# A transformer trunk in fp32r halves: squares on ScalarE, later panels, and a fifth seven-product pair in each second column pair

## The chip, the cores and the metric

One Trainium2 chip, one NeuronCore. The metric is the device time of one execution in microseconds; the kernel before took 2037.56 us, the median of three runs (2037.42 to 2037.96).

## The reference

Two layers over 256 frames of width 2048, in fp32. Each layer: RMS norm, one projection to 4352 columns, three groups of attention heads (A, B, C), an output projection added to x, and then the MLP, which the change touches:

```
x  = x + mixed @ w_out[l]
h2 = rmsnorm(x, norm2_g[l])
x  = x + jnp.square(jax.nn.relu(h2 @ w_up[l])) @ w_down[l]     # 2048 -> 8192 -> 2048
```

## The kernel before, in words

**Halves.** Every matrix product is made from fp32r halves. A weight block is split into w_hi (a cast on ScalarE, line 940) and w_lo (raw minus w_hi, on VectorE, line 1180). The tokens are split alike. A product is then three matmuls: hi by hi, lo by hi, hi by lo. Weights come in units of 128 x 1024 through a ring of 8 raw slots; w_hi and w_lo have 4 slots each, so unit u + 4 is split while unit u is multiplied. TensorE counts finished units in `unit_done`, ScalarE waits for it before it casts into a slot, VectorE waits for the cast. A few units get their w_lo in another way: ScalarE negates the raw weights, and a DMA of POOL's queue adds them up (`SUMMED_UNITS`; for the MLP `lo_own`).

**The MLP.** w_up is done in 16 chunks of 512 columns (`up_unit`, lines 635 and 638), w_down in turns of 16 blocks of 128 rows. Up and down alternate: three turns of [down-pair stretch, then four up chunks] in each layer, and a last half turn with plain rows behind it. A turn's down stretch has two column pairs, d = 0 and d = 1, each of 1024 output columns. In each column pair the 16 row blocks are taken as 8 pairs, kp = 0 to 7, two units each: block a and block b, four blocks apart.

**Plain and seven-product pairs.** A plain pair makes, for each of its two units, four quarters (2 row halves x 2 column halves) of three matmuls of 512 columns: 24 (lines 678, 681). A pair with kp in `SEVEN` = (1, 3, 5, 7) is a 2 x 2 block product with seven products (a Winograd form): 21 matmuls (`seven_products`, lines 645 to 649 and 728 to 732). It needs sums of blocks on both sides:

- of tokens, `s_raw` with halves s_hi, s_lo. Made once in a turn by `token_sums`, `s_hi` and `token_lo` from the fresh activations in `mlp_t`, and kept for both column pairs;
- of weights, `t_raw` (three sums of 128 x 512). VectorE makes two of them in `first_sums` (lines 1200, 1201; the second one changes a raw slot in place, so ScalarE's w_hi of that block waits for `t1_ready`), the others at lines 1184 and 1178. ScalarE casts t_hi (line 945), VectorE subtracts t_lo (line 1190). t_raw, t_hi and t_lo exist once: the next sums wait for `t_lo_ready`, the next t_hi for `sevens_done`.

Four of the seven-product sums run in PSUM banks 0 to 3; after d = 0 VectorE takes them out (`take_totals`, lines 1229 and 1231) behind the second w_lo of d = 1's first seven-product pair. Banks 4 to 7 start from x and go back to x (ScalarE, lines 970 and 979); at the end of d = 0 these are eight moves in a row.

**An up chunk's way to h.** After its eight units ScalarE and VectorE take the halves out of PSUM (lines 1105, 1560). A step later VectorE makes relu(v) * v (line 1566), then multiplies by `row_scale`, the row's 1/(mean square + eps) (line 1568). ScalarE casts h_hi (line 1110), VectorE subtracts h_lo (line 1581).

**The MLP's row norm.** VectorE sums the squares (line 1313), and two more small operations of it, the last a reciprocal (lines 1318, 1319), give 1/(mean square + eps); POOL makes the first norm's root with `rsqrt` (lines 1682, 1683). Row scales on VectorE and tiny matmuls spread the second norm's values over the partitions.

**Panels.** At the end of layer 0 the new x is transposed for the next layer on TensorE (line 743, `use_t`), read out by VectorE (line 1294), cast by ScalarE (992) and subtracted by VectorE (1306). Five of these panels lie in the last half turn, at steps DOWN3 + 21, 23, 25, 27 and 29. They wait for `x_summed`, the end of `add_totals` (line 1238), and share one bank.

**Order.** Every engine runs its own list, written out by step: at step s the engine's part of `mlp` first splits unit s + 4 (`split_hi`, `split_lo`), then does what the step's place in the turn calls for. Nothing on an engine overtakes.

Of the kernel before, what the change touches and what calls it, by code (L numbers as in the profile page):

```python
# [78 lines left out]
SEVENS = (LOOPS * 2 + 1) * len(SEVEN)  # L79
# [6 lines left out]
SUMMED_PAIR = [LOOP0 + LOOP_UNITS * i + 16 * d + m for i in range(LOOPS) for d in range(2) for m in (0, 8)]  # L86
# [30 lines left out]
for _n in range(4):  # L117
    T_USE[DOWN3 + 21 + 2 * _n] = ("x1", _n)
# [66 lines left out]
def encoder(nc, x_in, norm1_g, w_in, a_qnorm_g, a_knorm_g, a_rel_bias, b_qnorm_g, b_knorm_g, b_sinks, c_qnorm_g,  # L185
            c_knorm_g, c_lambda_q1, c_lambda_k1, c_lambda_q2, c_lambda_k2, c_subln_g, w_out, norm2_g, w_up, w_down,
            consts, out):
    with ExitStack() as ctx:
# [13 lines left out]
        w_lo = sb("w_lo", [P, AHEAD, 2, CW], F32R)  # L202
        head_in = sb("head_in", [P, RT * CW])
# [94 lines left out]
        row_total = sem("row_total")  # L298
        c_summed = sem("c_summed")
# [23 lines left out]
        x_summed = sem("x_summed")  # L323
        x_banked, x_back = sem("x_banked"), sem("x_back")
# [125 lines left out]
        def sevens_after(pl, d):  # L450

            return pl.l * SEVENS + (2 * pl.i + d + 1) * len(SEVEN)

# [31 lines left out]
        def _(sp):  # L485
# [104 lines left out]
        def _(pe):  # L590
# [72 lines left out]
            def pair_steps(pl, s, d, m):  # L663
                kp, half = m // 2, m % 2
# [3 lines left out]
                if kp in SEVEN:  # L668
# [15 lines left out]
            def seven_products(pl, s, d, kp, a, b):  # L684

                i, first, last = SEVEN.index(kp), kp == SEVEN[0], kp == KPS - 1
                _, number = seven_at(pl, s)
                if d == 0:
                    pe.wait_ge(s_done, pl.l * 2 * TURNS + 2 * pl.i + kp // 4 + 1)
                if first and d == 0:  # L690
                    pe.wait_ge(evicted[0], pl.evictions(18))
                swap = last or first and d == 1

                def s_tile(n):
                    return [t[:, i, n, :] for t in (s_hi, s_lo)]
# [237 lines left out]
        def _(act):  # L933
            def split_hi(pl, u, cols=CW):
                act.wait_ge(raw_loaded[u % RAWS], pl.at(16 * UNITS // RAWS, 16 * (u // RAWS + 1), 16 * LOOP_UNITS // RAWS))
                act.wait_ge(unit_done, pl.unit(u + 1))
                seven = seven_at(pl, u)
# [3 lines left out]
                if seven is not None and seven[0] == 1:  # L941
                    act.wait_ge(t_raw_ready, seven[1] + 1)
                    if seven[1]:
                        act.wait_ge(sevens_done, seven[1])
                    act.copy(t_hi[:, :, :], t_raw[:, :, :]).then_inc(t_hi_ready, 1)  # L945
# [155 lines left out]
            def activations(pl, s, part, c, k, n):  # L1101
# [9 lines left out]
                made = sums_made(pl, s, part, c, k, 2)  # L1111
                if made is not None:
# [3 lines left out]
                    act.copy(s_hi[:, where, :, :], s_raw[:, 0:nb, :, :]).then_inc(s_hi_ready, 1)  # L1116

# [44 lines left out]
        def _(dve):  # L1162
# [8 lines left out]
            def split_lo(pl, u, cols=CW):  # L1171
                after = seven_at(pl, u + 1)
                if after is not None and after[0] == 0:
                    first_sums(pl, u + 1)
                seven = seven_at(pl, u)
                if seven is not None and seven[0] == 0:
# [4 lines left out]
                                  w_hi[:, u % AHEAD, :, 0:cols].bitcast(F32), ALU.subtract).then_inc(split_done, 1)  # L1181
                if after is not None and after[0] == 0:
# [595 lines left out]
```

## Time and profile before

| | |
|---|---|
| median of the runs | 2037.56 us |
| profiled execution, its own time | 2036.9 us |
| its span (first to last instruction) | 2035.1 us |
| TensorE busy | 2028.2 us, 10602 matmuls |
| VectorE busy | 1517.8 us |
| ScalarE busy | 1161.0 us |
| POOL busy | 228.0 us |
| data moved | 411.36 MB, mean 202 GB/s |

Matmuls overlap: one of 512 columns is shown with some 0.39 us, but the next one starts 0.227 us later. Times in timelines count from the span's start, so an idle moment of TensorE is seen in the distance between two starts.

### The profile page before, as it was taken

How to read it: one execution, taken by the hardware profiler on the slowest of the kernel's cores; microseconds unless marked ns; L12 is line 12 of the kernel's file. 1: busy time of each engine (PE TensorE's matmuls, PEld its weight loads, DVE VectorE, ACT ScalarE, POOL GpSimd, SP SyncE). 2: the span in 40 equal slices, each digit the busy share in tenths (PEclk: the TensorE clock that was granted, in tenths of full speed). 3: DMA queues.
4: the chain of work that ended last, by engine and by line, in shares of the span. 5: the costliest groups of instructions: out<-in, count | busy, mean ns of one | idle time of the engine just before them, and what ended most of it. 6: DMA issues, size and time to landing. Idle time of an engine off the chain costs nothing.

```text
span 2035.1 us, 27169 instructions
## 1 busy us (share of the span) xinstructions
PE 2028.2 (100%) x10602; PEld 1702.0 (84%) x10602; DVE 1517.8 (75%) x1953; ACT 1161.0 (57%) x1540; POOL 228.0 (11%) x224
## 2 busy tenths in 40 slices
PE   9999999999999999999999999999999999999999
PEld 8887788888888888888888877888888888888887
DVE  7767566788779769868777775666887796797785
ACT  6557644466456457545545576445654564565463
POOL 6253100000000000002123531000000000000000
PEclk9999999999999999999999999999999999999999
DMA  9477866677668667766664778666776686677664
GB/s 304 131 230 190 219 199 181 185 217 230 187 196 246 197 197 211 224 189 202 199 177 142 219 196 229 187 183 188 228 216 189 196 244 193 202 214 219 189 205 137
DMA packets 182816, 411.36 MB, mean 202 GB/s; under 512 B 14122, under 2 KB 22800, under 8 KB 182688
## 3 DMA queue, kind: packets, MB, share of 16 engines
q1 hardware_dynamic: 173968, 379.52, 60.7%
q0 software_dynamic: 8544, 30.01, 8.1%
q8 instruction: 84, 1.38, 0.3%
q14 instruction: 44, 0.36, 0.1%
q10 hardware_dynamic: 176, 0.09, 0.0%
HBM read 377.95 MB, written 2.12 MB: 187 GB/s over the span
## 4 chain that ended last, share of the span: by engine, by line
PE 99%; DVE 1%; DMA 0%; issue 0%; SPq 0%; ACT 0%; ACTq 0%
PE psum L635 23%; PE psum L611 21%; PE psum L638 12%; PE psum L615 10%; PE psum L678 10%; PE psum L681 5%; PE psum L645 3%; PE psum L649 3%; PE psum L646 3%; PE psum L728 2%; PE psum L729 2%; PE psum L732 2%; PE psum L743 1%; PE psum L817 1%; PE psum L796 0%; PE psum L842 0%
## 5 line engine op out<-in xcount | busy, mean ns | idle before, releaser
L940 ACT CAST w_hi<-raw_ring 128x1024 fp32r<-128x1024 f32 (+1 forms) x720 | 743.7, 1041 | 710.1 <-PE psum L638 322.6
L1180 DVE TENSOR_TENSOR w_lo<-raw_ring,w_hi 128x1024 fp32r<-128x1024 f32 (+1 forms) x664 | 811.4, 1230 | 387.3 <-ACT w_hi L940 385.6
L635 PE MATMUL psum<-xt,w_hi 128*128 128x512 f32 x2048 | 513.3, 392 | 0.3 <-issue 0.3
L635 PEld LDWEIGHTS psum<-xt,w_hi 128*128 128x128 f32 x2048 | 368.8, 189 | 67.0 <-issue 0.7
L638 PEld LDWEIGHTS psum<-xt,w_lo 128*128 128x128 f32 x2048 | 279.4, 190 | 20.0
L638 PE MATMUL psum<-xt,w_lo 128*128 128x256 f32 x2048 | 285.6, 282 | 0.0
L611 PE MATMUL psum<-w_hi,xt 128*128 128x512 f32 (+1 forms) x1152 | 281.5, 386 | 0.1
L611 PEld LDWEIGHTS psum<-w_hi,xt 128*128 128x128 f32 x1152 | 202.4, 188 | 40.8 <-issue 2.9
L1737 POOL DMA_DIRECT2D lo_own<-raw_ring x28 | 24.3, 866 | 1361.2 <-ACT lo_own L956 1361.2
L678 PE MATMUL psum<-w_hi,ht_lo 128*128 128x512 f32 x448 | 174.4, 389 | 0.0
L678 PE MATMUL psum<-w_hi,ht_hi 128*128 128x512 f32 x448 | 174.4, 389 | 0.0
L611 PE MATMUL psum<-w_hi,ht_hi 128*128 128x512 f32 x384 | 153.2, 399 | 0.0
L611 PE MATMUL psum<-w_hi,ht_lo 128*128 128x512 f32 x384 | 149.9, 390 | 0.0
L615 PE MATMUL psum<-w_lo,xt 128*128 128x512 f32 (+1 forms) x576 | 147.6, 378 | 0.0
L615 PEld LDWEIGHTS psum<-w_lo,xt 128*128 128x128 f32 x576 | 105.0, 188 | 20.7
L615 PE MATMUL psum<-w_lo,ht_hi 128*128 128x512 f32 x384 | 103.0, 390 | 0.0
L1190 DVE TENSOR_TENSOR t_lo<-t_raw,t_hi 128x1536 fp32r<-128x1536 f32 x56 | 98.5, 1759 | 3.4 <-ACT t_hi L945 2.8
L678 PEld LDWEIGHTS psum<-w_hi,ht_lo 128*128 128x128 f32 x448 | 84.1, 188 | 17.2
L678 PEld LDWEIGHTS psum<-w_hi,ht_hi 128*128 128x128 f32 x448 | 84.1, 188 | 17.2
L945 ACT CAST t_hi<-t_raw 128x1536 fp32r<-128x1536 f32 x56 | 83.0, 1482 | 16.9 <-DVE t_raw L1178 11.0
L681 PE MATMUL psum<-w_lo,ht_hi 128*128 128x512 f32 x336 | 89.8, 389 | 0.0
L615 PEld LDWEIGHTS psum<-w_lo,ht_hi 128*128 128x128 f32 x384 | 72.1, 188 | 15.3
(212 smaller groups left out, 2462.1 us busy)
## 6 DMA issues: line engine op xcount, KB each, us to landing
raw_ring<-in_w_up_dram SPq DMA_DIRECT2D x256, 512.0 KB, 4.1
raw_ring<-in_w_down_dram SPq DMA_DIRECT2D x256, 512.0 KB, 4.6
raw_ring<-in_w_in_dram SPq DMA_DIRECT2D x128, 512.0 KB, 4.6
raw_ring<-in_w_out_dram SPq DMA_DIRECT2D x64, 512.0 KB, 4.9
w_lo<-raw_ring POOLq DMA_DIRECT2D x28, 512.0 KB, 6.6
lo_own<-raw_ring POOLq DMA_DIRECT2D x28, 512.0 KB, 6.8
raw_ring<-in_w_in_dram SPq DMA_DIRECT2D x16, 256.0 KB, 2.8
x<-in_x_dram SPq DMA_DIRECT2D x8, 256.0 KB, 7.6
```

What stands on the lines that cost most here:

```text
L611: pe.matmul(bank[r][:, 0:cols], t[:, kt, r * P:(r + 1) * P], w_hi[:, slot, j, 0:cols], start=first and j == 0 and n == 0, stop=False, skip ...
L615: mm = pe.matmul(bank[r][:, 0:cols], src[0][:, kt, r * P:(r + 1) * P], w_lo[:, slot, j, 0:cols], start=False, stop=last and j == 1, skip_g ...
L635: pe.matmul(bank[:, f, :], w_hi[:, w, j, f * P:(f + 1) * P], both, start=kt == 0, stop=False, skip_group_check=True)
L638: mm = pe.matmul(bank[:, f, 0:SEQ], w_lo[:, w, j, f * P:(f + 1) * P], xt[0][:, kt, :], start=False, stop=kt == KT - 1, skip_group_check=True)
L645: pe.matmul(bank, a_hi, b_hi, start=first, stop=False, skip_group_check=True)
L646: pe.matmul(bank, a_lo, b_hi, start=False, stop=False, skip_group_check=True)
L678: pe.matmul(quarter(r, h), t, w_hi[:, s % AHEAD, h, :], start=False, stop=False, skip_group_check=True)
L681: mm = pe.matmul(quarter(r, h), h_tile(kt, r)[0], lo_of(pl, s)[:, h, :], start=False, stop=True, skip_group_check=True)
L940: act.copy(w_hi[:, u % AHEAD, :, 0:cols], raw_ring[:, u % RAWS, :, 0:cols]).then_inc(hi_ready, 1)
L945: act.copy(t_hi[:, :, :], t_raw[:, :, :]).then_inc(t_hi_ready, 1)
L1180: dve.tensor_tensor(w_lo[:, u % AHEAD, :, 0:cols], raw_ring[:, u % RAWS, :, 0:cols], w_hi[:, u % AHEAD, :, 0:cols].bitcast(F32), ALU.subtr ...
L1190: dve.tensor_tensor(t_lo[:, :, :], t_raw[:, :, :], t_hi[:, :, :].bitcast(F32), ALU.subtract).then_inc(t_lo_ready, 1)
```

## The change

- The activations: VectorE makes max(v, 0) * row_scale in one operation, and ScalarE squares it twice, once into h_hi and once in place. `row_scale` is now the root of what it was: VectorE only sums, and POOL makes rstd with its power operation. The token sums move one to two steps later, behind h_lo.
- In d = 1 the pairs are taken in the order 0, 1, 3, 2, 5, 6, 4, 7, and kp 6 (`EXTRA`) becomes a seven-product pair there. So 3 stands right behind 1, and 6 right behind 5. The extra pair's token sums are made in d = 0, at steps 5 to 7, in `s_raw`, and their halves lie where `head_in` is.
- For the second of two such pairs (`follows_seven`) t_hi and t_lo are made two units later in ScalarE's and VectorE's lists, and the weights' first sums behind the t_lo of the first.
- The second DMA-summed unit of d = 1 moves from its 9th to its 13th unit.
- The first four late panels move one step later, to DOWN3 + 22, 24, 26 and 28.

```diff
+EXTRA = 6
+ORDER = [tuple(range(KPS)), (0, 1, 3, 2, 5, EXTRA, 4, 7)]
+SEVEN_AT = [(1, 3, 5, 7), (1, 2, 4, 5, 7)]
+TURN_SEVENS = sum(len(at) for at in SEVEN_AT)
...
-SUMMED_PAIR = [LOOP0 + LOOP_UNITS * i + 16 * d + m for i in range(LOOPS) for d in range(2) for m in (0, 8)]
+SUMMED_PAIR = [LOOP0 + LOOP_UNITS * i + m for i in range(LOOPS) for m in (0, 8, 16, 28)]
...
-    T_USE[DOWN3 + 21 + 2 * _n] = ("x1", _n)
+    T_USE[DOWN3 + 22 + 2 * _n] = ("x1", _n)
...
+        def follows_seven(pl, u):
+            return seven_at(pl, u) is not None and seven_at(pl, u - 2) is not None
...
             def split_hi(pl, u, cols=CW):
...
+                if follows_seven(pl, u - 2) and seven_at(pl, u - 2)[0] == 1:
+                    t_hi_of(seven_at(pl, u - 2)[1])
...
+                if seven is not None and seven[0] == 1 and not follows_seven(pl, u):
+                    t_hi_of(seven[1])
...
-                    act.copy(ht[0][:, 4 * q:4 * q + 4, :].rearrange("p k n -> p (k n)"), mlp_t[q % 2][:, :]).then_inc(h_hi, 1)
+                    act.activation(ht[0][:, 4 * q:4 * q + 4, :].rearrange("p k n -> p (k n)"), mlp_t[q % 2][:, :], ACT.Square)
+                    act.activation(mlp_t[q % 2][:, :], mlp_t[q % 2][:, :], ACT.Square).then_inc(h_hi, 1)
...
+                if part == "pair" and c == 0 and k == 6 and pl.i < LOOPS:
+                    act.wait_ge(extra_raw, pl.l * LOOPS + pl.i + 1)
+                    act.copy(extra_hi[:, :, :], s_raw[:, 0, :, :]).then_inc(extra_cast, 1)
...
             def split_lo(pl, u, cols=CW):
-                after = seven_at(pl, u + 1)
-                if after is not None and after[0] == 0:
+                if follows_seven(pl, u - 2) and seven_at(pl, u - 2)[0] == 1:
+                    t_lo_of(seven_at(pl, u - 2)[1])
+                after, seven = seven_at(pl, u + 1), seven_at(pl, u)
+                if after is not None and after[0] == 0 and seven is None:
                     first_sums(pl, u + 1)
...
+                if seven is not None and seven[0] == 1:
+                    if pair_at(pl, u)[1:] == (1, 2 * SEVEN_AT[1][0] + 1):
+                        take_totals(pl, pair_at(pl, u)[0])
+                    if not follows_seven(pl, u):
+                        t_lo_of(seven[1])
+                    if after is not None:
+                        first_sums(pl, u + 1)
...
-                    link(total)
-                    link(dve.tensor_scalar(tot, tot, 1.0 / D, EPS, ALU.mult, ALU.add))
-                    dve.reciprocal(rstd[:, 1, :], tot).then_inc(rstd_ready, 1)
+                    total.then_inc(row_total2, 1)
...
-                    link(dve.scalar_tensor_tensor(mlp_t[q % 2][:, :], mlp_t[q % 2][:, :], 0.0, mlp_t[q % 2][:, :], ALU.max, ALU.mult))
                     v = mlp_t[q % 2][:, :].rearrange("p (f q) -> p f q", f=4)
-                    dve.tensor_tensor(v, v, row_scale[:, :].unsqueeze(1).to_broadcast([P, 4, SEQ]), ALU.mult).then_inc(relu2, 1)
+                    dve.scalar_tensor_tensor(v, v, 0.0, row_scale[:, :].unsqueeze(1).to_broadcast([P, 4, SEQ]), ALU.max, ALU.mult).then_inc(relu2, 1)
...
+                if part == "pair" and c == 0 and k == 5 and pl.i < LOOPS:
+                    sums_of(slice(EXTRA % 4, EXTRA % 4 + 1), 1, extra_raw)
+                if part == "pair" and c == 0 and k == 7 and pl.i < LOOPS:
+                    dve.wait_ge(extra_cast, pl.l * LOOPS + pl.i + 1)
+                    dve.tensor_tensor(extra_lo[:, :, :], s_raw[:, 0, :, :], extra_hi[:, :, :].bitcast(F32), ALU.subtract).then_inc(extra_done, 1)
...
                 for n, u in enumerate(SUMMED_UNITS):
+                    if u == SUMMED_PAIR[0]:
+                        pool.wait_ge(row_total2, pl.l + 1)
+                        rsqrt(rstd[:, 1, :], small[:, 4, 0:RT], RT, 1.0 / D).then_inc(rstd_ready, 1)
```

## Rows read from the trace of the kernel before

**Rows 1.** The page: span, busy time by engine, granted clock, chain by engine.
```profile
span 2035.1 us, 27169 instructions
...
PE 2028.2 (100%) x10602; PEld 1702.0 (84%) x10602; DVE 1517.8 (75%) x1953; ACT 1161.0 (57%) x1540; POOL 228.0 (11%) x224
...
PEclk9999999999999999999999999999999999999999
...
PE 99%; DVE 1%; DMA 0%; issue 0%; SPq 0%; ACT 0%; ACTq 0%
```

**Rows 2.** By stretch: length, then busy (x count) of PE, PEld, DVE, ACT, POOL.
```profile
419.70:460.90 41.20, 41.12 (x182) 33.64 (x181) 38.90 (x42) 28.72 (x31) 1.74 (x2) 1.00 0.75 215
460.90:501.80 40.90, 40.90 (x182) 33.75 (x182) 33.92 (x32) 26.79 (x28) 0.87 (x1) 1.00 0.76 225
```

**Rows 3.** Timeline of TensorE, second column pair: start us, us, what.
```profile
460.94 0.39 PE L678 MATMUL psum<-w_hi,ht_hi 128*128 128x512 f32 x1
...
466.38 0.39 PE L645 MATMUL psum<-w_hi,ht_hi 128*128 128x512 f32 x1
...
471.17 0.39 PE L678 MATMUL psum<-w_hi,ht_hi 128*128 128x512 f32 x1
...
501.77 1.52 PE L635 MATMUL psum<-xt,w_hi 128*128 128x512 f32 x6
```

**Rows 4.** Timeline of VectorE, same stretch.
```profile
463.03 2.36 DVE L1180 TENSOR_TENSOR w_lo<-raw_ring,w_hi 128x1024 fp32r<-128x1024 f32 x2 [2.59 <-ACT w_hi L940]
465.31 2.28 DVE L1229 COPY totals<-psum 128x2048 f32<-128x2048 f32 x1
467.51 1.75 DVE L1190 TENSOR_TENSOR t_lo<-t_raw,t_hi 128x1536 fp32r<-128x1536 f32 x1
...
470.91 0.69 DVE L1201 TENSOR_TENSOR raw_ring<-raw_ring 128x512 f32<-128x512 f32 x1
...
473.37 0.69 DVE L1178 TENSOR_TENSOR t_raw<-raw_ring,t_raw 128x512 f32<-128x512 f32 x1
473.98 2.35 DVE L1180 TENSOR_TENSOR w_lo<-raw_ring,w_hi 128x1024 fp32r<-128x1024 f32 x2
476.25 1.75 DVE L1190 TENSOR_TENSOR t_lo<-t_raw,t_hi 128x1536 fp32r<-128x1536 f32 x1
478.13 0.69 DVE L1200 TENSOR_TENSOR t_raw<-raw_ring 128x512 f32<-128x512 f32 x1
478.74 0.69 DVE L1201 TENSOR_TENSOR raw_ring<-raw_ring 128x512 f32<-128x512 f32 x1
```

**Rows 5.** Timeline of ScalarE, same stretch.
```profile
471.71 2.00 ACT L940 CAST w_hi<-raw_ring 128x1024 fp32r<-128x1024 f32 x2 [3.06 <-DVE raw_ring L1201]
...
474.10 1.48 ACT L945 CAST t_hi<-t_raw 128x1536 fp32r<-128x1536 f32 x1 [0.39 <-DVE t_raw L1178]
```

**Rows 6.** Groups by line and form, VectorE and ScalarE: total us, mean ns.
```profile
L1566 DVE SCALAR_TENSOR_TENSOR head_sq<-head_sq 128x1024 f32<-128x1024 f32 x16 | 19.5, 1219 | 0.0
...
L1213 DVE TENSOR_TENSOR s_raw<-head_sq,s_raw 128x256 f32<-128x256 f32 x16 | 6.8, 425 | 0.5
...
L1110 ACT CAST ht_hi<-head_sq 128x1024 fp32r<-128x1024 f32 x16 | 16.8, 1052 | 26.3 <-DVE head_sq L1568 26.3
```

**Rows 7.** Timeline of TensorE, first transposes at layer 0's end.
```profile
990.64 1.07 PE L615 MATMUL psum<-w_lo,ht_hi 128*128 128x512 f32 x4
992.98 0.66 PE L743 MATMUL psum<-const,x 128*128 128x128 f32 x4 [1.28 <-DVE x L1238]
```

**Rows 8.** Timeline of TensorE and VectorE, step 29 of that end.
```profile
1016.73 0.60 PE L743 MATMUL psum<-const,x 128*128 128x128 f32 x4
...
1019.21 0.69 DVE L1294 TENSOR_TENSOR panel<-psum,cur 128x512 f32<-128x512 f32 x1
```

**Rows 9.** Groups by line and form, POOL.
```profile
L1683 POOL TENSOR_TENSOR rstd<-small 128x2 f32<-128x2 f32 x2 | 2.3, 1146 | 0.2
...
L1682 POOL TENSOR_SCALAR small<-small 128x2 f32<-128x2 f32 x2 | 2.2, 1092 | 70.6 <-DVE small L1313 70.6
```

More of the change, by code:

```diff
@@ L202, in encoder @@
         w_lo = sb("w_lo", [P, AHEAD, 2, CW], F32R)
+        with ExitStack() as extra:
+            extra_hi, extra_lo = [extra.enter_context(nc.sbuf_tensor(f"extra_{h}", [P, 4, P], F32R)) for h in ("hi", "lo")]
         head_in = sb("head_in", [P, RT * CW])
@@ L450, in sevens_after @@
         def sevens_after(pl, d):
-            return pl.l * SEVENS + (2 * pl.i + d + 1) * len(SEVEN)
+            return pl.l * SEVENS + pl.i * TURN_SEVENS + sum(len(SEVEN_AT[e]) for e in range(d + 1))
         def k_blocks(kp):
@@ L684, in seven_products @@
             def seven_products(pl, s, d, kp, a, b):
-                i, first, last = SEVEN.index(kp), kp == SEVEN[0], kp == KPS - 1
+                first, last = kp == SEVEN[0], kp == KPS - 1
                 _, number = seven_at(pl, s)
@@ L940, in split_hi, with t_hi_of @@
                 act.copy(w_hi[:, u % AHEAD, :, 0:cols], raw_ring[:, u % RAWS, :, 0:cols]).then_inc(hi_ready, 1)
[L941 to L945, printed above, removed]
+                if seven is not None and seven[0] == 1 and not follows_seven(pl, u):
+                    t_hi_of(seven[1])
                 if is_summed(pl, u) and not has_own_lo(pl, u):
                     act.activation(w_lo[:, u % AHEAD, :, :], raw_ring[:, u % RAWS, :, :], ACT.Copy, scale=-1.0).then_inc(lo_negated, 1)
+            def t_hi_of(number):
+                act.wait_ge(t_raw_ready, number + 1)
+                if number:
+                    act.wait_ge(sevens_done, number)
+                act.copy(t_hi[:, :, :], t_raw[:, :, :]).then_inc(t_hi_ready, 1)
             def negate_ahead(pl, u):
@@ L1185, in split_lo, with t_lo_of @@
                                       ALU.subtract).then_inc(t2_ready, 1)
-                if seven is not None and seven[0] == 1:
-                    if pair_at(pl, u)[1:] == (1, 2 * SEVEN[0] + 1):
-                        take_totals(pl, pair_at(pl, u)[0])
-                    dve.wait_ge(t_hi_ready, seven[1] + 1)
-                    dve.tensor_tensor(t_lo[:, :, :], t_raw[:, :, :], t_hi[:, :, :].bitcast(F32), ALU.subtract).then_inc(t_lo_ready, 1)
+            def t_lo_of(number):
+                dve.wait_ge(t_hi_ready, number + 1)
+                dve.tensor_tensor(t_lo[:, :, :], t_raw[:, :, :], t_hi[:, :, :].bitcast(F32), ALU.subtract).then_inc(t_lo_ready, 1)
             def first_sums(pl, u):
@@ L1205, in token_sums, with sums_of @@
                 own, _, nb = s_places(b)
-                fs = slice(own.start - 8 * b, own.stop - 8 * b, own.step)
+                sums_of(slice(own.start - 8 * b, own.stop - 8 * b, own.step), nb, s_raw_ready)
+            def sums_of(fs, nb, ready):
                 a1, a2 = (t[:, :].rearrange("p (f q) -> p f q", f=4)[:, fs, :] for t in mlp_t)
```

38 lines of the change are left out of this document (20 added, 18 removed).

## The prediction

> **What bounds the kernel now.** I read the page's busy times and its chain of work first: TensorE is busy 2028.2 of the span's 2035.1 us and holds 99% of the chain, VectorE 75% and ScalarE 57% [rows 1]. So only two things move the end: matmuls that go away, and moments in which TensorE waits. Next I read the busy times by stretch, for one turn. The first column pair takes 41.2 us and VectorE works 38.90 of it. The second takes 40.9 us and VectorE works 33.92 [rows 2]. By the shares there are 7 us of room in the second pair, for a change that brings VectorE about 4.5 us more. The shares don't say where that room lies, so I read the second pair of layer 0, turn 0, instruction by instruction [rows 3 to 5]. It lies in one hole of 2.59 us ahead of the two w_lo at 463.03, where VectorE waits for ScalarE's w_hi (ScalarE is at the eight moves between banks and x), and near the end. From 463.03 on VectorE runs without a hole until after 490 us. The other five turns have the same order, and the distance from the end of the first t_lo to the end of its product pair is 1.91 to 1.97 us in all six.
>
> The profiled execution took 2036.9 us, its span 2035.1. I work against 2036.9; the median of the runs, 2037.56, lies 0.66 higher, and that is added at the end.
>
> **What goes: matmuls.** In each of three turns of two layers one more pair is done with 7 instead of 8 products, three matmuls of 512 columns less. A pair of 21 matmuls runs from 466.38 to 471.17 [rows 3], 0.228 us for each. 6 x 3 x 0.228 = 4.1 us, or 0.68 us a turn, if nothing waits. By the Trainium skill (TensorE: Matmul & The Clock Gate, Back-to-back issue gap) a matmul of this width costs 0.216 us at full clock; by that the same 18 would be worth 3.9 us.
>
> **What comes: VectorE's part of a pair.** A seven-product pair needs, beside its two w_lo, two first sums, two more t_raw and a t_lo: four operations of 0.69 us and one of 1.75 [rows 4], 4.5 us. In the second pair the sevens are now the kp 1, 3, 5, 6, 7; call them A to E, with plain pairs ahead of A, between B and C, and between D and E. B stands right behind A, D right behind C. t_raw, t_hi and t_lo exist once, so B's first sums wait for A's t_lo, and B's w_hi waits for B's first sums, which change the raw weights in place.
>
> I follow the program order with the durations of turn 0. Up to A nothing moves: w_lo twice at 463.03, the totals at 465.31 (2.28 us), t_lo of A at 467.51, done at 469.26 [rows 4].
>
> - B's first sums start 0.13 us after t_lo (476.25 + 1.75 = 478.00, next one at 478.13) and take 1.30 (478.13 to 478.74 + 0.69) [rows 4]: 469.39 to 470.69.
> - ScalarE's cast follows 0.11 us behind (470.91 + 0.69 = 471.60, cast at 471.71) and two take 2.00 [rows 4, 5]: w_hi of B's first block is there at 471.85. TensorE is done with A at 471.17 [rows 3]. It waits 0.7 us.
> - VectorE goes on with two t_raw (0.69 each, 0.03 between) until 472.14 and B's first w_lo, which begins 0.61 us behind the start of the last t_raw (473.37, 473.98) and takes 1.22, half of the 2.35 of two and their overlap [rows 4]: done at 473.28. TensorE wants it after two matmuls, at 472.35. It waits another 0.95 us.
> - ten matmuls later, at 475.7, it wants t_hi. ScalarE has cast three w_hi by 473.8 and needs 1.48 [rows 5]: 475.3, in time. VectorE makes two more w_lo and then t_lo, 475.46 to 477.21; TensorE wants it at 477.05. It waits 0.2 us.
>
> I add an estimated 0.08 us of refilling for each of these waits. B ends at 478.0, where 471.17 + 21 x 0.227 would be 475.9: 2.1 us lost. VectorE then has C's sums, w_lo (three), t_raw (two) and t_lo, D's sums and t_raw before D's first w_lo. The same pitches put the end of that w_lo at 489.05. TensorE, after 24 matmuls of the plain pair and 21 of C, wants it at 488.66: 0.5 us lost with the refilling. D's t_lo comes just in time, E has 0.4 us to spare. The stretch ends at 503.7 instead of 501.77 [rows 3]: 2.6 us of waits less 0.68 saved, 1.9 us a turn, **11.5 us** in six turns. Bounds: nothing lost (0) if VectorE keeps up after all; 3.0 a turn if B and D each wait as B does and the first column pair waits too.
>
> **Squares by ScalarE.** A chunk loses one of two VectorE passes (1.22 us each) and gets one more ScalarE pass, which I price like the cast it stands beside, 1.05 us [rows 6]. The square goes before h_hi is told, so the chunk is ready about as late as before: one VectorE pass out, one ScalarE pass in. In the up stretches both engines have holes, so this is worth 0. A rule of the Trainium skill speaks against it: ScalarE: Activation LUTs, Rules for kernel authors, tells one to leave max and multiply to VectorE, which it calls up to three times faster (for bf16 and one source). These rows of 1024 fp32 elements show the reverse, 1.05 against 1.22; by the rule the pass would cost time, by the rows it gains 0.17, and in either case beside TensorE.
>
> The pass that VectorE saves lies in the *first* column pair. There the sums for the extra block come in: four additions of 128x128, of which only the 128x256 form is shown, 0.425 us [rows 6]; each costs between half of that and all of it, I take 0.29, with a cast on ScalarE (0.6) and a subtraction (0.69). VectorE comes out 0.6 to 1.3 us later, which the hole of 2.59 us swallows. Were that hole gone, the delay would go into A and B one to one. That is also why the relief doesn't reach B: behind the hole VectorE starts when ScalarE lets it, as before. In the queues, the cast of the extra block holds up w_hi and t_hi of kp 5 by 1.4 us, which are made some 2 us before they are wanted. TensorE's added wait for the extra block is long fulfilled: 0, at most a wait's 0.1 us a turn.
>
> **The moved negation.** The second block that is summed by DMA goes from the 9th to the 13th of the column pair. ScalarE negates it four steps later, at about 482.6, while it waits for D's sums: 0. POOL's sum lands in time for 495 and no other is queued behind it.
>
> **Later panels.** At the layer's end the transposes wait 1.28 us for x (990.64 + 4 x 0.227 = 991.54; they start at 992.98) [rows 7]. One step later x has long been there: -1.4 us, once, as the last layer has none. Late next: the transposes of steps 28 and 29 now follow each other and share a bank. The read-out of a panel starts 2.5 us after its transposes and takes 0.69 (1016.73, 1019.21) [rows 8], 3.17 in all; the next transposes come after 0.4 + 2.72. I take 0.1 lost. Net **-1.3 us**; between -1.4 and 0.
>
> **rstd on POOL.** VectorE's two small operations go to POOL, 1.09 + 1.15 us [rows 9], and VectorE's row scales wait for them. What is queued behind them on VectorE is one panel. A w_lo in between ends about as late as POOL does, and TensorE uses the scales only 3 us later: 0. On POOL the next sum by DMA is 16 steps away.
>
> **Sum.** 2036.9 + 11.5 - 1.3 = 2047.1; + 0.66 = **2047.8 us**, 0.5% slower.
>
> **The rivals.**
>
> *Hidden* (0.15): VectorE's 7 us of room serve after all, because w_lo of A starts earlier than 463.03 or the sums are spread otherwise. Then only the matmuls and the panels count: 2036.9 - 4.1 - 1.3 + 0.7 = 2032.2, faster. For it: the shares of rows 2. Against: from 463.03 each start in rows 4 follows an end. It decides from the point where A's t_lo is done 1.7 us earlier, at 467.6.
>
> *Half* (0.11): only the wait for w_hi, 0.7 a turn, shows, because w_lo comes right with it. That pays for the matmuls: 2036.9 - 1.3 + 0.7 = 2036.3, the same within 0.2%.
>
> *More* (0.07): the extra cast and sums also make the first column pair late (its VectorE is 94% busy), or D waits as long as B: 3.0 a turn, 2054.
>
> *Clock* (0.01): a wait brings TensorE's granted clock down. If each of 12 waits left one block of 12 matmuls at 1.2 GHz, that is 12 x 2.7 = 32 us, 2080. Against it: the wait of 1.28 us in rows 7 left the granted clock at its full level in every slice [rows 1]. The Trainium skill (TensorE: Matmul & The Clock Gate, The HAM clock gate) has an idle array fall back to half its clock; nothing of that shows here.
>
> **Chances.** The forecast 0.66 (its own range 2044 to 2052), and the rivals as above. No change within 0.2%, which is 4 us and about what a measurement tells apart, is *half* and a sliver of the forecast: 0.12. Faster is *hidden*, 0.16 with rounding; slower the rest, 0.72. The range from 2034 to 2053 leaves out *hidden* and the upper ends.
>
> **What would show it.** In the changed profile, of a second column pair: TensorE's wait ahead of B's first matmul (0.7, released by ScalarE's w_hi), ahead of its third (1, by VectorE's w_lo), and 0.4 in D; VectorE without a hole through the pair; no wait at the layer's first transposes. Wrong if A and B join without a wait, if the first w_lo comes much before 2.1 us into the pair, or if TensorE waits in the first column pair where it did not.

## The result, and the profile after

The changed kernel takes **2047.76 us** (median of 4 runs, 2047.65 to 2048.52), beside 2037.49 us of the kernel before on the same chip: a ratio of **1.0051, 95% interval [1.0038, 1.0064]**. It is 10.3 us slower; 2047.8 was forecast.

The page after, with the span, the busy times by engine, the granted clock in 40 slices, and the chain by engine:

```profile
span 2046.7 us, 27223 instructions
...
PE 2031.8 (99%) x10584; PEld 1697.0 (83%) x10584; DVE 1517.7 (74%) x1977; ACT 1196.5 (58%) x1584; POOL 224.7 (11%) x228
...
PEclk9999999999999999999999999999999999999999
...
PE 89%; DVE 8%; ACT 2%; issue 1%; DMA 0%; DVEq 0%; ACTq 0%
```

Beside [rows 1]: the 18 matmuls are gone (10602 to 10584), VectorE's sum is 1517.7 us, 0.1 less, ScalarE has 35.5 us more, and the clock stays at full. Only the chain has changed. VectorE holds 8% of it instead of 1%, because the chain is followed back from each wait of TensorE through the whole run of VectorE's work that released it. The waits themselves are far shorter than 8%.

Where they stand is read from one pair stretch, layer 0, turn 0. From its first matmul to the first one of the up chunks it takes 83.98 us, where it took 82.06; the six turns take 83.98 to 84.08. Its two column pairs by stretch (length, then busy time and count of PE, PEld, DVE, ACT, POOL):

```profile
420.72:462.10 41.38, 41.30 (x183) 33.91 (x182) 39.06 (x46) 30.46 (x33) 1.71 (x2) 1.00 0.74 213
462.10:504.70 42.60, 41.10 (x178) 32.58 (x176) 38.65 (x38) 27.24 (x29) 0.87 (x1) 1.00 0.67 205
```

Beside [rows 2]: VectorE's work in the second column pair went from 33.92 to 38.65 us, 4.7 more: the 4.5 that a pair costs and 0.2 of other work. TensorE is there for 42.60 us and busy for 41.10. The idle 1.5 us are in TensorE's timeline (start, duration, in brackets the idle time before it and its releaser):

```profile
471.66 0.61 PE L744 MATMUL psum<-t_lo,s_hi 128*128 128x512 f32 x2
472.83 0.50 PE L653 MATMUL psum<-w_hi,ht_hi 128*128 128x512 f32 x1 [0.56 <-ACT w_hi L954]
473.16 0.40 PE L654 MATMUL psum<-w_hi,ht_lo 128*128 128x512 f32 x1
474.26 0.50 PE L657 MATMUL psum<-w_lo,ht_hi 128*128 128x512 f32 x1 [0.70 <-DVE w_lo L1203]
...
478.20 0.50 PE L744 MATMUL psum<-t_lo,ht_hi 128*128 128x512 f32 x1
...
489.44 0.39 PE L654 MATMUL psum<-w_hi,ht_lo 128*128 128x512 f32 x1
490.04 0.50 PE L657 MATMUL psum<-w_lo,ht_hi 128*128 128x512 f32 x1 [0.21 <-DVE w_lo L1203]
```

Matmuls that follow each other start 0.227 us apart. What a start is late beyond that is the loss: 0.72 at B's first matmul, 0.87 at its third, 0.19 at B's t_lo, 0.37 at D's third. The matmul behind each of the four comes another 0.11 late (472.83 to 473.16 is 0.33). Together 2.59 us. The idle times in brackets are smaller, since a matmul is shown to last 0.39.

VectorE's timeline of the same moments has the cause:

```profile
463.96 2.36 DVE L1203 TENSOR_TENSOR w_lo<-raw_ring,w_hi 128x1024 fp32r<-128x1024 f32 x2 [1.49 <-ACT w_hi L954]
466.24 2.28 DVE L1262 COPY totals<-psum 128x2048 f32<-128x2048 f32 x1
468.44 1.75 DVE L1220 TENSOR_TENSOR t_lo<-t_raw,t_hi 128x1536 fp32r<-128x1536 f32 x1
470.32 0.69 DVE L1230 TENSOR_TENSOR t_raw<-raw_ring 128x512 f32<-128x512 f32 x1
470.93 0.69 DVE L1231 TENSOR_TENSOR raw_ring<-raw_ring 128x512 f32<-128x512 f32 x1
...
472.99 2.35 DVE L1203 TENSOR_TENSOR w_lo<-raw_ring,w_hi 128x1024 fp32r<-128x1024 f32 x2
```

Behind its hole, now 1.49 instead of 2.59 us [rows 4], it works without a stop: A's w_lo, totals, A's t_lo, and only then B's first sums. ScalarE's cast for B starts 0.11 us behind them, at 471.73, and had stood still for 5.47 us:

```profile
471.73 2.00 ACT L954 CAST w_hi<-raw_ring 128x1024 fp32r<-128x1024 f32 x2 [5.47 <-DVE raw_ring L1231]
```

### The profile page after: what moved, and what is told of

It is laid out like the page before. It is cut to its first block, busy times and chain, and to the rows that moved or that the text cites. A ratio compares the mean times of both kernels' runs of the same rounds, so it can differ in the third digit from the quotient of the medians.

```text
span 2046.7 us, 27223 instructions
## 1 busy us (share of the span) xinstructions
PE 2031.8 (99%) x10584; PEld 1697.0 (83%) x10584; DVE 1517.7 (74%) x1977; ACT 1196.5 (58%) x1584; POOL 224.7 (11%) x228
## 4 chain that ended last, share of the span: by engine, by line
PE 89%; DVE 8%; ACT 2%; issue 1%; DMA 0%; DVEq 0%; ACTq 0%
PE psum L643 23%; PE psum L619 20%; PE psum L646 12%; PE psum L623 10%; PE psum L686 7%; PE psum L689 3%; DVE w_lo L1203 3%; PE psum L657 2%; PE psum L653 2%; PE psum L654 2%; DVE t_lo L1220 1%; PE psum L755 1%; PE psum L744 1%; PE psum L741 1%; PE psum L740 1%
## 5 line engine op out<-in xcount | busy, mean ns | idle before, releaser
L686 PE MATMUL psum<-w_hi,ht_hi 128*128 128x512 f32 x400 | 155.8, 390 | 0.0
L686 PE MATMUL psum<-w_hi,ht_lo 128*128 128x512 f32 x400 | 155.8, 389 | 0.0
L619 PE MATMUL psum<-w_hi,ht_hi 128*128 128x512 f32 x384 | 153.2, 399 | 0.0
L619 PE MATMUL psum<-w_hi,ht_lo 128*128 128x512 f32 x384 | 149.9, 390 | 0.0
L1220 DVE TENSOR_TENSOR t_lo<-t_raw,t_hi 128x1536 fp32r<-128x1536 f32 x62 | 109.0, 1757 | 6.5 <-ACT t_hi L965 4.8
L623 PE MATMUL psum<-w_lo,ht_hi 128*128 128x512 f32 x384 | 103.2, 390 | 0.0
L965 ACT CAST t_hi<-t_raw 128x1536 fp32r<-128x1536 f32 x62 | 91.8, 1480 | 9.0 <-DVE t_raw L1201 9.0
L686 PEld LDWEIGHTS psum<-w_hi,ht_hi 128*128 128x128 f32 x400 | 75.1, 188 | 15.5
L686 PEld LDWEIGHTS psum<-w_hi,ht_lo 128*128 128x128 f32 x400 | 75.1, 188 | 15.5
L619 PEld LDWEIGHTS psum<-w_hi,ht_hi 128*128 128x128 f32 x384 | 72.1, 188 | 15.1 <-issue 1.0
```

Of the source, the lines that this page charges most:

```text
L619: pe.matmul(bank[r][:, 0:cols], t[:, kt, r * P:(r + 1) * P], w_hi[:, slot, j, 0:cols], start=first and j == 0 and n == 0, stop=False, skip ...
L623: mm = pe.matmul(bank[r][:, 0:cols], src[0][:, kt, r * P:(r + 1) * P], w_lo[:, slot, j, 0:cols], start=False, stop=last and j == 1, skip_g ...
L686: pe.matmul(quarter(r, h), t, w_hi[:, s % AHEAD, h, :], start=False, stop=False, skip_group_check=True)
L1220: dve.tensor_tensor(t_lo[:, :, :], t_raw[:, :, :], t_hi[:, :, :].bitcast(F32), ALU.subtract).then_inc(t_lo_ready, 1)
```

## The experiments

"Stretch" is the pair stretch of layer 0, turn 0, from first matmul to first matmul of the up chunks.

| kernel | median us | ratio to before, 95% | stretch us |
|---|---|---|---|
| before | 2037.5 | | 82.06 |
| the change | 2047.76 | 1.0051 [1.0038, 1.0064] | 83.98 |
| 1 no fifth pair | 2035.47 | 0.9989 [0.9980, 0.9999] | 82.00 |
| 2 fifth pair alone | 2052.72 | 1.0075 [1.0060, 1.0090] | 84.49 |
| 3 short totals | 2036.40 | 0.9994 [0.9984, 1.0003] | 82.14 |
| 4 neighbours later | 2044.37 | 1.0033 [1.0021, 1.0044] | 83.43 |
| 5 first sums on POOL | 2052.68 | 1.0070 [1.0055, 1.0085] | 84.11 |
| 6 B's sums in the hole | 2039.20 | 1.0009 [0.9999, 1.0018] | 82.53 |
| 7 the same, third DMA sum | 2042.08 | 1.0022 [1.0013, 1.0031] | 83.05 |
| 8 B's and D's sums ahead | 2036.55 | 0.9995 [0.9986, 1.0004] | 82.15 |
| 9 the same, third DMA sum | 2034.78 | 0.9986 [0.9977, 0.9995] | 81.71 |

The theory at the outset: the fifth pair costs 11.5 us by VectorE's order between A and D, the panels give 1.3 back, and the squares give nothing. The first rival: VectorE's relief by the squares does reach B. The second: it isn't the order behind the hole that makes B late.

### 1. The change without the fifth pair

```diff
-ORDER = [tuple(range(KPS)), (0, 1, 3, 2, 5, EXTRA, 4, 7)]
-SEVEN_AT = [(1, 3, 5, 7), (1, 2, 4, 5, 7)]
+ORDER = [tuple(range(KPS))] * 2
+SEVEN_AT = [(1, 3, 5, 7)] * 2
...
```

The lines not shown here take away the extra pair's token sums and put the second DMA sum of d = 1 back to its 9th unit.

> The changed kernel without the fifth seven-product pair: both column pairs keep the order 0 to 7 with the sevens 1, 3, 5, 7; squares on ScalarE, rstd on POOL and the later panels stay. Theory (all of the loss comes from the waits of B and D, the rest of the change only takes the panels' wait away): 2037.5 - 1.4 = 2036.1 us, and no wait of TensorE in a second column pair. Rival (squares on ScalarE or rstd on POOL cost something of their own): 2037.5 or more.

2035.47, about 2 us faster than before. By stretches of the trace: the layer transition with its transposes 365.08 instead of 366.43, the six pair stretches 81.97 to 82.00 instead of 82.04 to 82.08, the two half turns 0.15 less together, in all 1.9. So the rest of the change is a small gain, and it is the fifth pair that makes the change slow.

### 2. The fifth pair alone

The kernel before with the new order, the fifth pair and its sums, and the later token sums; squares, rstd and panels stay as they were. The lines are shown against the kernel before.

```diff
+ORDER = [tuple(range(KPS)), (0, 1, 3, 2, 5, EXTRA, 4, 7)]
+SEVEN_AT = [(1, 3, 5, 7), (1, 2, 4, 5, 7)]
...
+                if part == "pair" and c == 0 and k == 5 and pl.i < LOOPS:
+                    sums_of(slice(EXTRA % 4, EXTRA % 4 + 1), 1, extra_raw)
```

> The kernel before with the fifth pair and its order alone: squares, rstd and panels as before. Theory (VectorE's relief in the first column pair is swallowed by the hole ahead of the second one, so its absence is too): the same waits of B and D, 2.6 us a turn, and the panels' 1.4 us back: 2047.8 + 1.4 = 2049.2. Rival (the relief reaches B): VectorE comes 1.2 us later to every B, six times, 2056.

2052.72: 5.0 above the change, where 1.4 were expected, and the rival's 2056 isn't reached. The stretch is 84.49. B and D wait as in the change (0.70, 0.87, 0.18, 0.38 late), so the squares indeed don't reach B. Most of the half microsecond that a stretch takes more than in the change is in the *first* column pair. TensorE's timeline there, VectorE's ahead of the first of the two places, and the same place in the kernel before:

```profile
438.08 0.39 PE L654 MATMUL psum<-w_hi,ht_lo 128*128 128x512 f32 x1
438.35 0.50 PE L657 MATMUL psum<-w_lo,ht_hi 128*128 128x512 f32 x1
...
457.61 0.50 PE L657 MATMUL psum<-w_lo,ht_hi 128*128 128x512 f32 x1
```

```profile
437.08 1.22 DVE L1202 TENSOR_TENSOR w_lo<-raw_ring,w_hi 128x1024 fp32r<-128x1024 f32 x1
```

```profile
436.17 1.22 DVE L1180 TENSOR_TENSOR w_lo<-raw_ring,w_hi 128x1024 fp32r<-128x1024 f32 x1
...
437.52 0.43 PE L649 MATMUL psum<-w_lo,ht_hi 128*128 128x512 f32 x1
```

The w_lo ends at 438.30 and TensorE takes it at 438.35, 0.05 late. In the kernel before the same w_lo ended at 437.39 and was taken at 437.52, just in time; in the change it ends at 437.65, which counted from the stretch's first matmul is 0.75 earlier than in the kernel before. Here it is 0.12 later than there; the extra sums come only after it, and what has changed ahead of it is the place of the turn's own token sums, now behind h_lo. At the second place, behind the extra sums, TensorE is 0.09 late. With 0.11 of refilling behind each, and once more in A, that is 0.47 a turn, 2.8 in six; the transition costs 1.25 more than in the change and the half turns 0.5, together 4.6. The pass that the squares save is the cover for the moved and the extra token sums: without it the first column pair is late too.

### 3. Short totals

In `take_totals` only 64 of each bank's 512 columns are taken, so the first column pair's sums are left out of the result for the rest.

```diff
-                    dve.tensor_copy(totals[:, :, :], psum[:, 0:4, :]).then_inc(totals_out, 1)
...
+                    dve.tensor_copy(totals[:, :, 0:64], psum[:, 0:4, 0:64]).then_inc(totals_out, 1)
...
```

The later turns' additions to the totals are shortened alike, and zeros are filled in once, in the up stretch.

> The changed kernel, but the totals that VectorE takes ahead of A's t_lo are 64 of 512 columns of each bank, some 0.3 instead of 2.28 us; the other columns are left out (a fill of zeros of the totals stands in the up stretch of the layer's beginning). Theory (B waits because VectorE's list reaches its sums and its w_lo 2 us late): A's t_lo, B's sums, cast and w_lo come 2.0 us earlier, B's waits go, D's 0.5 stays: 2047.8 - 6 x 2.1 = 2035.2. Rival (two such pairs side by side wait for each other because t_raw, t_hi and t_lo exist once): B's waits stay, 2046 or more.

2036.4. VectorE's totals, and what TensorE still waits for:

```profile
465.21 0.41 DVE L1262 COPY totals<-psum 128x256 f32<-128x256 f32 x1
```

```profile
475.30 0.50 PE L744 MATMUL psum<-t_lo,ht_hi 128*128 128x512 f32 x1
...
487.15 0.50 PE L657 MATMUL psum<-w_lo,ht_hi 128*128 128x512 f32 x1 [0.21 <-DVE w_lo L1203]
```

1.87 us less on VectorE between A's w_lo and B's sums, and 1.84 less in the stretch. B's two waits at its start are gone; its t_lo is still 0.15 late. D's wait is 0.37 as before, to the hundredth, though VectorE got there earlier.

### 4. Neighbours later in the turn

```diff
-ORDER = [tuple(range(KPS)), (0, 1, 3, 2, 5, EXTRA, 4, 7)]
-SEVEN_AT = [(1, 3, 5, 7), (1, 2, 4, 5, 7)]
+ORDER = [tuple(range(KPS)), (0, 1, 2, 3, 5, 4, EXTRA, 7)]
+SEVEN_AT = [(1, 3, 5, 7), (1, 3, 4, 6, 7)]
...
```

The second DMA sum moves along, to the plain pair 4.

> The changed kernel with the second column pair in the order 0, 1, 2, 3, 5, 4, 6, 7: sevens at places 1, 3, 4, 6, 7, so that the first two neighbours (3 and 5) stand behind a plain pair after A, away from the totals, and the other two (6 and 7) are the last ones; the second block summed by DMA is that of the plain pair 4. Worked out with the same durations: VectorE has gained on TensorE by then, 0.3 us of wait at the first neighbours, 0.8 at the last ones; 1.1 of waits less 0.68 a turn is 0.4, six times 2.6, less 1.4 for the panels: 2038.7 (2036 to 2042). Rival (neighbours wait for the single tiles wherever they stand, about 2.1 each): 2047 to 2057.

2044.37: above the range of 2036 to 2042 and below the rival's 2047. Away from the totals the first neighbour loses 0.24 + 0.11 instead of 2.1, as worked out. The last pair of the turn, kp 7 behind kp 6, loses 1.62 instead of 0.8. TensorE, ScalarE and VectorE there:

```profile
497.13 0.61 PE L744 MATMUL psum<-t_lo,extra_hi 128*128 128x512 f32 x2
497.93 0.50 PE L653 MATMUL psum<-w_hi,ht_hi 128*128 128x512 f32 x1 [0.18 <-ACT w_hi L954]
...
499.55 0.50 PE L657 MATMUL psum<-w_lo,ht_hi 128*128 128x512 f32 x1 [0.89 <-DVE w_lo L1203]
```

```profile
495.88 2.94 ACT L954 CAST w_hi<-raw_ring 128x1024 fp32r<-128x1024 f32 x3 [3.96 <-DVE raw_ring L1231]
```

```profile
497.14 3.49 DVE L1203 TENSOR_TENSOR w_lo<-raw_ring,w_hi 128x1024 fp32r<-128x1024 f32 x3
```

The first of the three w_hi is ready at 496.93 and TensorE starts at 497.93, at the end of the second. In `seven_products` the last pair has `swap`: it begins with its second block, whose w_hi comes 0.95 later and whose w_lo 1.14 later than the first block's. I had priced it like B.

### 5. First sums on POOL

```diff
+            def sums_ahead(l, i, j):
...
+                pool.tensor_tensor(s_raw[:, j, :, :].rearrange("p n q -> p (n q)"), b22, b12, ALU.subtract)
+                pool.tensor_tensor(b12, b12, b11, ALU.subtract).then_inc(ahead_sums, 1)
...
```

With the sums made elsewhere, the first w_lo of B and D goes ahead of their other two t_raw, and their t_hi and t_lo are made in two operations each. Experiments 6 and 7 do this for B, 8 and 9 for both.

> The changed kernel, in which POOL makes the two first weight sums of B and D (four operations of 128x512 a turn) right behind the DMA sum at the start of the second column pair, long before VectorE comes to them; the first goes into a free row of s_raw, so VectorE's w_lo of B no longer stands behind A's t_lo plus two sums, and the t_hi and t_lo of B and D are made in two operations each. Theory: what TensorE waits for in B and D is the amount of VectorE's work between the start of A's first w_lo and D's first w_lo, which has no hole. Up to D's third matmul the changed kernel waits 2.48 us a turn; without four sums (2 x 1.33 us a turn) nothing or up to 0.3 us is left. Then the matmuls count: 2035.5 (the kernel with squares, POOL's rstd and the panels, without the fifth pair) less 4.1 is 2031.4, with the rest 2031.4 to 2033.3; I take 2032, faster than both kernels. Rival: POOL cannot take them over: its operations on 128x512 are late for B (they would have to end after 470 us in turn 0), or slow VectorE's passes while they run. Then the waits stay in part and the time is 2036 or more.

2052.68, the rival's side, and slower than the change. POOL and VectorE, the same stretch of time (start, duration):

```profile
459.65 1.97 POOL L1787 TENSOR_TENSOR s_raw<-raw_ring 128x512 f32<-128x512 f32 x1 [8.88 <-issue]
461.58 1.75 POOL L1788 TENSOR_TENSOR raw_ring<-raw_ring 128x512 f32<-128x512 f32 x1
470.97 1.34 POOL L1787 TENSOR_TENSOR s_raw<-raw_ring 128x512 f32<-128x512 f32 x1 [7.63 <-issue]
472.26 1.74 POOL L1788 TENSOR_TENSOR raw_ring<-raw_ring 128x512 f32<-128x512 f32 x1
```

```profile
460.39 1.79 DVE L1239 TENSOR_TENSOR t_raw<-raw_ring 128x512 f32<-128x512 f32 x1
462.21 1.67 DVE L1245 TENSOR_TENSOR t_raw<-raw_ring,t_raw 128x512 f32<-128x512 f32 x1
...
471.08 1.77 DVE L1229 TENSOR_TENSOR t_raw<-raw_ring 128x512 f32<-128x512 f32 x1
472.89 1.67 DVE L1245 TENSOR_TENSOR t_raw<-raw_ring,t_raw 128x512 f32<-128x512 f32 x1
```

These four t_raw took 0.69 us elsewhere. Each of them ends 0.55 us behind the end of the POOL operation beside it (462.18 behind 461.62, 463.88 behind 463.33, 472.85 behind 472.31, 474.56 behind 474.00), whenever it began: by these ends VectorE doesn't run slower, it stands still until POOL's operation is over. The Trainium skill (SBUF — State Buffer, SBUF: two separate sides) has this as a rule: a VectorE operation with two SBUF inputs and a GpSimd operation that reads SBUF want the same port pair, the one that starts first holds it for its whole length, and the other blocks. The trace agrees: these four t_raw began after POOL's operation and ended behind it, and the w_lo that VectorE had begun at 459.26, ahead of POOL, kept its 1.22 us. B's sums came at 459.65 and held up A's t_raw; D's came at 470.97, in the middle of B. Four sums off VectorE would have saved 2.7 us a turn; these four waits cost it 4.1 in turn 0. TensorE is 0.40 us late in A and 1.98 at B's ninth matmul, the first one with the second block's w_lo, which stands behind two of the held t_raw.

Three of the six stretches take 85.5 to 85.7 us, the others 84.1 to 84.3. The same waits stand in all six; in the three longer ones TensorE's granted clock fell behind them. The row behind the wait of turn 1 (behind the busy times of the five engines stands the granted clock):

```profile
649.70:653.00 3.30, 3.30 (x10) 2.53 (x9) 3.30 (x5) 0.00 (x0) 0.00 (x0) 0.50 0.81 268
```

0.50 is the lower of the clock's two levels, 1.2 GHz. Matmuls start 0.43 us apart there instead of 0.227, and the stretch is 1.4 us longer. Turns 3 and 4 show the same. These three falls are 4.2 of the 4.9 us by which this kernel is slower than the change; without them it would be at some 2048.4, an estimate. Of the four runs the one with a mean granted clock of 0.999 took 2049.78 us, the three with 0.998 took 2052.56 to 2052.87. What POOL's sums did by themselves is to put other waits in the place of those that they took away.

### 6. B's first sums in VectorE's hole

```diff
+                if seven is not None and seven[0] == 0 and pair_at(pl, u)[1] == 1 and made_ahead(pl, u + 2):
+                    sums_ahead(pl, u + 2)
                 dve.wait_ge(hi_ready, pl.unit(u + 1))
```

> The changed kernel, in which VectorE itself makes B's two first sums, in the hole of 1.49 us ahead of A's first w_lo (462.47 to 463.96 in turn 0); D's stay where they are. Theory (VectorE has no hole from A's first w_lo to D's, so the waits add up to its work there): 1.33 us less work gives 1.3 us less waiting a turn, no more: of 2.57 us some 1.3 to 1.4 are left, moved from B's start to B's t_lo and to D. 2035.5 - 4.1 + 6 x 1.35 = 2039.5 (2038 to 2041). Rival (each wait has its own cause in the order, B's sums behind A's t_lo): B's two waits of 0.8 and 1.0 go whole and only those at B's t_lo and in D stay, 0.3 and 0.5 a turn: 2035.5 - 4.1 + 6 x 0.8 = 2036.2.

2039.2, near the theory's 2039.5 and not the rival's 2036.2. VectorE, with the two sums in the hole, of which 0.30 us is left:

```profile
462.44 0.68 DVE L1254 TENSOR_TENSOR s_raw<-raw_ring 128x512 f32<-128x512 f32 x1
463.04 0.69 DVE L1255 TENSOR_TENSOR raw_ring<-raw_ring 128x512 f32<-128x512 f32 x1
464.03 2.36 DVE L1228 TENSOR_TENSOR w_lo<-raw_ring,w_hi 128x1024 fp32r<-128x1024 f32 x2 [0.30 <-ACT w_hi L973]
```

Nothing waits at B's start any more; there the rival was right, for both waits went whole. B's t_lo is 0.48 late instead of 0.19, and D's third matmul 0.38, so the time came out near the theory's, and the number alone doesn't decide between the two. The step on which the prediction rests is shown directly: B was late because its sums stood behind A's t_lo, with the totals ahead of it. Two moves take part in this: the sums in the hole free B's w_hi, and B's first w_lo is also free of the two t_raw that stood ahead of it.

### 7. A third DMA sum beside it

```diff
-NEGATED_AHEAD = 6
+NEGATED_AHEAD = 5
...
-SUMMED_PAIR = [LOOP0 + LOOP_UNITS * i + m for i in range(LOOPS) for m in (0, 8, 16, 28)]
+SUMMED_PAIR = [LOOP0 + LOOP_UNITS * i + m for i in range(LOOPS) for m in (0, 8, 16, 22, 28)]
```

> The kernel in which VectorE makes B's first sums in its hole, and beside it the first unit of the plain pair behind B (the 7th unit of the second column pair) gets its w_lo by ScalarE's negation and a DMA of POOL's queue instead of by VectorE; every negation for such a DMA comes 5 units ahead instead of 6. Theory (the waits are the amount of VectorE's work between A's and D's first w_lo): the kernel without the DMA sum took 2039.2 and still waits 0.59 us at B's t_lo and 0.49 in D in turn 0, 1.1 a turn with the refilling. The w_lo that goes takes 1.14 us from start to start, so both waits go: 2039.2 - 6 x 1.08 = 2032.7 (2032 to 2034.5), faster than the kernel before by some 4.8 us. Rival: VectorE isn't what is short any more; the third negation (1.05 us of ScalarE) pushes B's second w_hi and its t_hi back, or the DMA's sum lands late for TensorE. Then B's t_lo waits as before and the time stays at 2038 or more.

2042.08, slower by 2.9 instead of faster by 6.5: my theory of an amount of work fell. B's t_lo is 0.06 late instead of 0.48, so the unit that VectorE no longer splits did help there. D's third matmul is 0.37 late all the same, and three more waits of D came with it, 0.23, 0.04 and 0.28 and 0.11 behind each. ScalarE shows where those are from:

```profile
485.02 1.05 ACT L974 CAST w_hi<-raw_ring 128x1024 fp32r<-128x1024 f32 x1 [3.95 <-DVE raw_ring L1281]
485.97 1.06 ACT L998 ACTIVATE lo_own<-raw_ring 128x1024 fp32r<-128x1024 f32 x1
486.93 1.99 ACT L974 CAST w_hi<-raw_ring 128x1024 fp32r<-128x1024 f32 x2
```

With 5 ahead instead of 6, the negation for the plain pair behind D falls between D's two w_hi, when ScalarE had idled for 3.95 us just before. Experiment 9, which has the third DMA sum and the negation elsewhere, has none of the three above 0.02 us in turn 0; it also has D's sums ahead.

And D's 0.37 is now plain: in turn 0 it is 0.37 or 0.38 in the change and in experiments 2, 3, 6 and 7. In each of them TensorE waits for B's t_lo, and from there neither engine waits for the other up to D. VectorE needs 11.84 us from the end of that t_lo to the end of D's first w_lo (478.14 to 489.98 in the change; 11.84 or 11.85 in all six turns of these five kernels); TensorE, from 478.20, would be there at 489.67. Time won ahead of B's t_lo can't arrive at D.

### 8. B's and D's sums ahead

As 6, and VectorE also makes D's sums ahead of C's t_lo, which has time to spare.

```diff
+                    if after is not None and made_ahead(pl, u + 1) and ahead_row(pl, u + 1) == 1:
+                        sums_ahead(pl, u + 1)
                     if not follows_seven(pl, u):
                         t_lo_of(seven[1])
```

> The same order of the sums, with only the changed kernel's two DMA sums in the second column pair. Theory (order): the kernel with B's sums alone in the hole took 2039.2 and waited 0.59 at B's t_lo and 0.49 at D's first w_lo, in turn 0; D's goes, B's stays: 2039.2 - 6 x 0.49 = 2036.3. Rival (amount): VectorE is without a hole up to D's second w_lo, which comes 1.1 us behind its first and is then what is late: half of D's wait or all of it stays, 2037.5 to 2039.2.

2036.55. In turn 0 only B's t_lo is late, 0.47 + 0.11, and one matmul in D by 0.10. D's first w_lo is no longer behind C's t_lo and D's sums. The work is the same but for D's t_hi and t_lo, now in two operations each; what changed is the order, and the time followed it, as the theory's 2036.3 had it.

### 9. The same with a third DMA sum

As 8, with the sum of experiment 7, its negation 5 units ahead and all others 6.

> VectorE makes the first sums of both neighbours ahead: B's in the hole ahead of A's first w_lo, D's ahead of C's t_lo (which had 1 us and more to spare), so that D's w_lo no longer stands behind C's t_lo and two sums. And the first unit of the plain pair behind B gets its w_lo by DMA, its negation 5 units ahead, while all others stay 6 ahead, so that ScalarE makes the one for the plain pair behind D while it waits for D's sums and not between D's two w_hi. Theory (order within the room): in the kernel with the third DMA sum D alone waited 0.49 at its first w_lo, 0.34 at the second, and 0.15 and 0.40 at its t_hi and t_lo, the last three from the misplaced negation; all of these go, and 0.17 at B's t_lo stays. A turn's pair stretch is 82.0 - 0.68 + 0.2 = 81.5 us, the whole 2035.5 - 4.1 + 6 x 0.2 = 2032.6 (2031.5 to 2034): faster than both kernels. Rival (amount): VectorE has no hole between C's w_lo and D's, so what is put ahead of C's t_lo makes that one or D's second w_lo as late as D's first one was; 0.5 a turn stays, 2034.5 to 2036.

2034.78, faster than both kernels: 0.9986 [0.9977, 0.9995] of before, 13 us less than the change. It is still above the theory's 2031.5 to 2034 and inside the rival's 2034.5 to 2036, though D's wait, which the rival kept, is gone. VectorE, and TensorE at D:

```profile
481.56 0.69 DVE L1266 TENSOR_TENSOR s_raw<-raw_ring 128x512 f32<-128x512 f32 x1
482.16 0.69 DVE L1267 TENSOR_TENSOR raw_ring<-raw_ring 128x512 f32<-128x512 f32 x1
482.76 1.75 DVE L1278 TENSOR_TENSOR t_lo<-t_raw,t_hi 128x1536 fp32r<-128x1536 f32 x1
484.43 1.22 DVE L1238 TENSOR_TENSOR w_lo<-raw_ring,w_hi 128x1024 fp32r<-128x1024 f32 x1
```

```profile
486.77 0.39 PE L679 MATMUL psum<-w_hi,ht_lo 128*128 128x512 f32 x1
487.00 0.39 PE L682 MATMUL psum<-w_lo,ht_hi 128*128 128x512 f32 x1
```

D's third matmul follows its second by 0.23 us. The six stretches take 81.71 to 81.99; with no wait left, the full worth of the matmuls would make it 81.32 from experiment 1's 82.00, and the theory had 81.5. What is left in turn 0 is 0.03, 0.06 and 0.11 in B and 0.10 in D; two of the six turns have 0.27 more at the start of the second column pair, whose cause stays open. The six stretches are together 1.9 us above six times 81.5, most of the 2.2 us by which the time lies above the theory's 2032.6. Against experiment 1, without the fifth pair, this kernel is 0.7 us ahead, which these intervals don't tell apart.

## Why the time came out as predicted, and the step that missed

The waits of turn 0, as late starts of TensorE:

| place | predicted | measured |
|---|---|---|
| B's first matmul (w_hi) | 0.7 | 0.72 |
| B's third (w_lo) | 0.95 | 0.87 |
| B's t_lo | 0.2 | 0.19 |
| D's third (w_lo) | 0.4 | 0.37 |
| refilling, each wait | 0.08 | 0.11 |
| matmuls saved | -0.68 | -0.68 (3 x 0.227) |
| turn | +1.9 | +1.92 to +2.03 |

The six turns cost 11.8 us, where 11.5 stood; the transition gives 1.05 back, where 1.3 stood, and the half turns 0.16. That is 10.6 by the stretches; the medians differ by 10.3. The 0.08 of refilling stood without a row. The trace before has it where a pair stretch meets its first seven-product pair: the matmul at 425.73 comes 0.31 us behind the one at 425.42, which had waited.

- *The hole and the order behind it.* Shown, not only argued: shortening the totals (3) and moving B's sums ahead of A (6) both take away B's first two waits. The 7 us of room by VectorE's shares [rows 2] were really the hole, and room behind D that came too late.
- *D.* The size was right. That it hangs on B's t_lo alone, and not on how late VectorE is on the whole, was not in the prediction, and cost experiment 7 a part of its forecast; the larger part went to the misplaced negation.
- *Squares by ScalarE, priced at 0.* This step missed. They don't reach B, as argued, and without the fifth pair they give a few hundredths a turn (1). But with the fifth pair's token sums they keep the first column pair clear: 0.47 a turn without them (2). The prediction set these sums against the hole of the second column pair and overlooked that a w_lo of the first was just in time already (ended at 437.39, taken at 437.52). That the total came out right in spite of it is luck: the change brings the relief and the sums together. The durations held: the one VectorE pass is 1.22 and the two ScalarE passes 1.04 to 1.06 each, as priced from [rows 6].

```profile
L1598 DVE SCALAR_TENSOR_TENSOR head_in<-head_in,row_scale 128x1024 f32<-128x1024 f32 x16 | 19.5, 1218 | 0.0
...
L1128 ACT ACTIVATE ht_hi<-head_in 128x1024 fp32r<-128x1024 f32 x16 | 16.9, 1055 | 0.0
```

- *Later panels, -1.3.* The wait of [rows 7] is gone: the transposes follow the matmuls by the usual distance.

```profile
1000.13 1.07 PE L623 MATMUL psum<-w_lo,ht_hi 128*128 128x512 f32 x4
1001.04 0.60 PE L755 MATMUL psum<-const,x 128*128 128x128 f32 x4
```

  The transition is 1.05 us shorter in the change and 1.35 in experiment 1.
- *Moved negation and rstd, 0.* Nothing of either is among TensorE's waits. How little a negation's place may move is seen in experiment 7.
- *Hidden* named its own condition, A's t_lo done 1.7 us earlier. Experiment 3 fulfils it (1.9) and lands at 2036.4, not at *hidden*'s 2032.2, because B's t_lo and D stay. *Half* would have needed B's w_lo to come with its w_hi; it came 0.87 late. *More* shows in experiment 2, where the first column pair is late too, at 2052.7. *Clock* did not show in the change: waits of up to 0.87 us left the granted clock at 1.00 in both stretches read above. It is no empty rival, though: in experiment 5 the clock fell in three turns of six behind waits of some 0.4 and 2.0 us, at 1.4 us a fall, where the rival had 2.7.

## What to carry to other kernels

Read room on an engine off the critical path as a place in its order, not as a share: what counts is the work between the event that lets it start and the result that the bound engine wants next. A wait brings the two engines into step again, so time won ahead of one wait does nothing for the next, and each has to be taken away by its own reordering; here the first sums of B and D, made earlier, turned a loss of 10 us into the time of the kernel before (8), and a third DMA sum into a gain of 2.7 (9), of which 2.0 came without the fifth pair (1). Before a saving off the critical path is priced at nothing, look at what the same change adds or moves in the same stretch, for the saving may be its cover.

## What the runs showed of the hardware

- A POOL subtraction of SBUF operands holds up a t_raw of VectorE that comes behind it until it is over (5); the t_raw then ends 0.55 us later (1.67 to 1.79 us instead of 0.69, four times in turn 0). On this kernel POOL's idle 89% isn't free room for such sums.
- A wait costs TensorE 0.11 us more than its length: the matmul behind the one that waited starts 0.33 us after it, not 0.227, at the waits read above. A wait of 0.05 us pays it in full (experiment 2).
- Matmuls of 512 columns, each with its own weight load, start 0.227 us apart at the full clock where nothing waits, and 0.43 us apart while the granted clock is at 0.50 (5).
- The granted clock can fall behind a wait: in experiment 5 TensorE waited some 0.4 us in A and 2.0 in B in every turn, and the clock fell in three of the six. Behind the change's waits of up to 0.87 us it did not fall.
